# One round of lead for the u rows in a two-layer decoder trunk, fetched in pairs with the v rows

**Profile.** One profiled execution on the slowest core, in us unless ns is written; L12 is line 12 of the kernel. 1 busy time (PEld: TensorE's weight loads), 2 busy tenths in 40 slices (PEclk: granted clock), 3 DMA queues, 4 the chain that ended last, 5 costly groups with the idle time before them and its releaser, 6 DMA issues.

```text
span 1615.1 us, 18050 instructions
## 1 busy us (share of the span) xinstructions
PE 1096.4 (68%) x5265; PEld 611.2 (38%) x5265; DVE 1060.4 (66%) x2633; ACT 753.7 (47%) x2538; POOL 1029.0 (64%) x1030
## 2 busy tenths in 40 slices
PE   7986777786876577765667668786667746444445
PEld 7974454353453144422233335343225313111111
DVE  2658978665675895865575688675557596767442
ACT  2224446454436453365543643535543747444442
POOL 0006766766666775667765777567776777777772
PEclk9999898887898799977787789888889878667778
DMA  9878999999999999999999999999999999999997
GB/s 346 317 327 315 409 411 412 410 412 409 412 411 410 409 407 411 414 409 409 409 413 412 408 391 410 412 412 409 409 411 391 392 409 409 409 410 409 410 409 280
DMA packets 163299, 641.50 MB, mean 397 GB/s; under 512 B 18522, under 2 KB 18818, under 8 KB 151170
## 3 DMA queue, kind: packets, MB, share of 16 engines
q0 software_dynamic: 147456, 536.94, 83.6%
q1 hardware_dynamic: 15746, 103.43, 15.8%
HBM read 639.24 MB, written 1.05 MB: 396 GB/s over the span
## 4 chain that ended last, share of the span: by engine, by line
DMA 33%; PE 24%; POOL 22%; issue 9%; DVE 7%; ACT 4%; POOLq 0%; ACTq 0%; DVEq 0%; PEldq 0%
DMA v_ring<-in_v,idx_all 28%; PE acc L1617 11%; POOL u_ring L473 9%; POOL v_ring L473 9%; PE bank L1355 4%; DMA u_ring<-in_u,idx_all 4%; PE bank L1359 3%; DVE u_ring L967 2%; PE bank L1333 2%; POOL w_ring L473 2%; POOL arena L473 2%; PE bank L1567 2%; DMA arena<-in_v,idx_all 1%; ACT ez L1235 1%; ACT diag L1243 1%
## 5 line engine op out<-in xcount | busy, mean ns | idle before, releaser
L1617 PE MATMUL acc<-v_ring,diag 128*64 128x512 f32 x1536 | 462.1, 751 | 293.7 <-DMA v_ring<-in_v,idx_all 202.5
L473 POOL DMA_INDIRECT u_ring<-in_u,idx_all x448 | 457.5, 1021 | 278.6 <-issue 134.5
L473 POOL DMA_INDIRECT v_ring<-in_v,idx_all x448 | 449.4, 1003 | 239.0 <-PE acc L1617 121.3
L967 DVE SCALAR_TENSOR_TENSOR u_ring<-u_ring,xrep 128x1024 f32<-128x1024 f32 x336 | 397.7, 1225 | 274.1 <-DMA u_ring<-in_u,idx_all 269.2
L1617 PEld LDWEIGHTS acc<-v_ring,diag 128*64 128x64 f32 x1536 | 134.0, 169 | 598.2 <-issue 329.0
L1026 ACT ACTIVATE arena<-bank 128x512 f32<-128x512 f32 (+1 forms) x58 | 31.0, 552 | 366.5 <-PE bank L1355 185.9
L1238 ACT ACTIVATE act_w<-ez,gz 128x1 f32<-128x1 f32 x512 | 170.3, 380 | 8.5
L1235 ACT ACTIVATE ez<-zz,z 128x1 f32<-128x1 f32 x512 | 170.3, 379 | 8.6
L1230 ACT ACTIVATE zz<-z 128x2 f32<-128x2 f32 x256 | 49.9, 195 | 177.0 <-DVE u_ring L967 121.4
L1617 PE MATMUL acc<-arena,xrep 128*64 128x512 f32 x256 | 74.7, 739 | 82.2 <-DMA arena<-in_v,idx_all 78.2
L1617 PE MATMUL acc<-v_ring,xrep 128*64 128x512 f32 x256 | 72.6, 715 | 79.8 <-DMA v_ring<-in_v,idx_all 79.5
(11 more groups left out here) (179 smaller groups left out, 1395.2 us busy)
## 6 DMA issues: line engine op xcount, KB each, us to landing
w_ring<-in_wall SPq DMA_DIRECT2D x80, 1024.0 KB, 8.4
u_ring<-in_u,idx_all POOLq DMA_INDIRECT x448, 14.3
v_ring<-in_v,idx_all POOLq DMA_INDIRECT x448, 14.2
kept<-in_wall SPq DMA_DIRECT2D x6, 1024.0 KB, 12.7
u_ring<-in_wall SPq DMA_DIRECT2D x4, 1024.0 KB, 10.0
arena<-in_wall SPq DMA_DIRECT2D x3, 1024.0 KB, 10.7
h<-in_x SPq DMA_DIRECT2D x2, 512.0 KB, 8.6
xrep<-in_gains SPq DMA_DIRECT2D x2, 512.0 KB, 14.2
```

The source lines that it names most:

```text
L473: nc.gpsimd.indirect_dma_start(out=ring[:, r, :], out_offset=None, in_=table, in_offset=bass.IndirectOffsetOnAxis(ap=idx_all[:, at:at + 1] ...
L967: ins = V.scalar_tensor_tensor(out=ring[:, r, :], in0=ring[:, r, :], scalar=1.0, in1=token_rows(first + n)[r % PACK], op0=ALU.mult, op1=AL ...
L1617: ins = M(acc[half(r % PACK), s], diagonal((first + n) * RING + r), ring[:, r, s], start=False, stop=last and q + PACK == RING)
```

**Starting point.**

| what | value |
|---|---|
| time, median of 3 runs | 1618.24 us (1617.24 to 1619.3) |
| the profiled execution's own time | 1616.86 us |
| its span | 1615.1 us |
| busy: TensorE, VectorE, ScalarE, GpSimd | 68%, 66%, 47%, 64% |
| moved by DMA | 641.50 MB, mean 397 GB/s |
| of it by the queue of gathers | 536.94 MB |

**Reference program.**

```python
def peer(h, norm_g, w_q, sub_keys, u, v):
    ...
    xn = rmsnorm(h, norm_g).reshape(T, D)
    q = (xn @ w_q).reshape(T, PEER_HEADS, PEER_DKEY)
    s1 = jnp.einsum('thd,nd->thn', q[..., :half], sub_keys[0]).astype(jnp.float32)
    s2 = jnp.einsum('thd,nd->thn', q[..., half:], sub_keys[1]).astype(jnp.float32)
    ...
    experts = (e1 * N_KEYS + e2).reshape(T, PEER_HEADS * PEER_TOPK)
    gates = jax.nn.softmax(cs, axis=-1).reshape(T, PEER_HEADS * PEER_TOPK)

    def chunk(args):
        xc, ec, gc = args
        uc = jnp.take(u, ec, axis=0)
        z = jnp.einsum('td,ted->te', xc, uc).astype(jnp.float32)
        act = jax.nn.gelu(z) * gc
        vc = jnp.take(v, ec, axis=0)
        return jnp.einsum('te,ted->td', act.astype(vc.dtype), vc)
    ...
```

**Modification.** VectorE and ScalarE work round 0 first and then, before step n of a plan, round n+1 where they worked round n; TensorE keeps its order. GpSimd asks for a pair of `u` rows of round n, then a pair of `v` rows of round n-1, and so on; the last round's `v` rows come alone. The wait for indices counts a whole part of heads. ScalarE copies `acc` into `h` behind the first round of a phase and not ahead of it.

```diff
--- before.py
+++ after.py
@@ -65,6 +65,7 @@
 LENT_FIRST = W_KV
 GAINS = 1 + 1 + 3 * TILES
 EARLY_ROUNDS = 6
+LEAD = 1
 PAIRS = TILES * (LEVELS + 2 + NJH)
 SCORED = 5
 DIAGS, LAST_DIAGS = 10, 32
@@ -357,7 +358,7 @@
         def by_slot(a, heads):
             return a[:, 0:heads, :].rearrange("p n (q s) -> p n q s", s=PACK)
 
-        def run(rows_of, mixer, route, plans=PLANS):
+        def run(rows_of, mixer, route, plans=PLANS, lead=0):
 
             def side(phase):
                 yield from mixer(phase)
@@ -373,11 +374,16 @@
             late = side(0)
             while 0 not in parts:
                 step(late, 0)
+            def rows_at(n):
+                if n < PHASES * ROUNDS:
+                    rows_of(n // ROUNDS, n % ROUNDS, n % ROUNDS + 1)
+
+            for n in range(lead):
+                rows_at(n)
             for phase in range(PHASES):
                 following = side(phase + 1) if phase + 1 < PHASES else iter(())
-                plan = plans[phase]
-                for done, kinds in enumerate(plan):
-                    rows_of(phase, done, done + 1)
+                for done, kinds in enumerate((plans[phase] + [""] * ROUNDS)[0:ROUNDS]):
+                    rows_at(phase * ROUNDS + done + lead)
                     for kind in kinds:
                         if kind == "R":
                             next(parts[phase])
@@ -385,9 +391,6 @@
                             step(late, phase)
                         else:
                             step(following, phase + 1)
-                if len(plan) < ROUNDS:
-                    rows_of(phase, len(plan), ROUNDS - GROUPS)
-                    rows_of(phase, ROUNDS - GROUPS, ROUNDS)
                 assert next(late, "over") == "over" and next(parts[phase], None) is None
                 assert phase + 1 == PHASES or phase + 1 in parts
                 late = following
@@ -486,7 +489,8 @@
             def u_rows(n, pairs=range(HELD)):
                 ring, arrived, _ = u_place(n)
                 if n % GROUPS == 0 and pairs[0] == 0:
-                    pool.wait_ge(idx_ready, PACK * PACK * (n // GROUPS + 1))
+                    routed = next(first + heads for first, heads in PARTS if n // GROUPS % HEADS < first + heads)
+                    pool.wait_ge(idx_ready, PACK * PACK * (n // ROUNDS * HEADS + routed))
                 for r in range(pairs[0] * PACK, (pairs[-1] + 1) * PACK):
                     if n == 0:
                         lent_back(r // 2)
@@ -510,15 +514,11 @@
                     fetch(ring, arrived, v_d, n, r)
 
             u_rows(0)
-            v_rows(0)
-            for n in range(1, LAST):
-                u_rows(n)
-                v_rows(n)
-            u_rows(LAST)
-            for n in range(LAST, PHASES * ROUNDS):
-                if n + 1 < PHASES * ROUNDS:
-                    u_rows(n + 1)
-                v_rows(n)
+            for n in range(1, PHASES * ROUNDS):
+                for q in range(HELD):
+                    u_rows(n, (q,))
+                    v_rows(n - 1, (q,))
+            v_rows(PHASES * ROUNDS - 1)
 
 
         @block.vector
@@ -983,7 +983,7 @@
             level_buffers = ((qe, ke), (xn[:, :], raw))
             link(V.memset(ones[:, :], 1.0))
             dve.wait_ge(x_in, 16)
-            run(gather, mixer, route, DVE_PLANS)
+            run(gather, mixer, route, DVE_PLANS, LEAD)
 
 
         @block.scalar
@@ -1209,14 +1209,14 @@
 
                         act.wait_ge(u_used, HELD + SLOTS // PACK * phase)
                         tokens(phase, first + n)
+                    for q in range(HELD):
+                        pair_of(first + n, q)
                     if phase and lo + n == 0:
                         earlier = PHASE_OF[phase - 1][1]
                         act.wait_ge(acc_done, phase)
                         tick(A.activation(h[:, earlier, 0:512], acc[:, 0:512], ACT.Copy))
                         link(A.activation(h[:, earlier, 512:D], acc[:, 512:D], ACT.Copy))
                         act.sem_inc(acc_read, 1)
-                    for q in range(HELD):
-                        pair_of(first + n, q)
                     if first + n == EARLY_ROUNDS - 2:
                         tokens(phase, EARLY_ROUNDS)
 
@@ -1250,7 +1250,7 @@
             link(A.activation(warm[:, :], qe[:, 0:1], ACT.Exp))
             act.wait_ge(consts_in, 16 * EARLY)
             give(lbl[:, :, :], lbl[:, :, :], ACT.Exp)
-            run(gather, mixer, route)
+            run(gather, mixer, route, lead=LEAD)
 
 
         @block.tensor
```

**Effect.** The kernel now needs 3.2% more time.

The changed kernel takes 1668.88 us (median of 4 runs, 1666.17 to 1672.85) beside 1617.74 us for the kernel before in the same session: a ratio of 1.0316, with a 95% interval of 1.0294 to 1.0339. It is 51 us slower. Its profiled execution has a span of 1666.5 us.

What follows compares the result with a forecast made beforehand. Gathers were taken to bound the kernel from about 135 us to the end; 3 + 8.5 + 6 + 3 = 20 us, less some 6 us of dips and slack, gave about 12 us slower: 1630 us, range 1614 to 1647 us.

Steps and rivals of the forecast that it cites:

- 3 us at the start: Start, 136.6 us: GpSimd must wait for the first used pair of u, whose second row ends at 139.6 us; about 3 us.
- 8.5 us ahead of phase 3: Ahead of phase 3: first u rows wait for a weight buffer, v rows stand behind them; 8 to 9 us lost.
- 6 us ahead of phases 1 and 2: Before phases 1 and 2: last routing step and tokens' copies come after round 15, not round 14; 3 us each.
- 3 us for a full VectorE at the starts of phases: Starts of phases: VectorE is full there, charged with 3 us.
- 6 us of dips regained: Later dips of the transfer rate, together about 6 us in the kernel before; some 6 us taken off the sum.
- some slack: Slack the forecaster did not see, taken off the sum with the dips; no size of its own given.
- Only about 16 rows, 20 us, are then outstanding.: Before phases 1 and 2: rows outstanding during the last routing step and tokens' copies, where it was some 24.
- the 24 that the forecast took: Rows taken to be outstanding before phases 1 and 2 in the kernel before: some 24, against about 16 after.
- took the mixer's steps for covered: Steps inside phases: no charge in the sum; rival, 16 outstanding rows cover every step, near 1613 us, faster 0.16.

**Why the prediction was right in its direction and wrong in its size.**

Forecast were 1630 us, 1614 to 1647 us, and slower with a chance of 0.68. Slower was right; with 1668.9 us the loss is 51 us and not 12. The forecast was a sum: 3 us at the start, 8.5 us ahead of phase 3, 6 us ahead of phases 1 and 2 and 3 us for a full VectorE at the starts of phases, less 6 us of dips regained and some slack (the four terms give 20.5 us, which it rounded to 20). Below, "lost" is the time that windows of 27 us lose against 410 GB/s.

**The main cause.** Before, the 8 u rows of a round landed first, and then 8 v rows for 10 us (8 x 512 KB at 410 GB/s). VectorE worked its step in those 10 us, ahead of TensorE. In the kernel before it began such a step at 682 us and was through with it 4.62 us before the next u row landed:

```profile
698.72 1.23 DVE L967 SCALAR_TENSOR_TENSOR u_ring<-u_ring,xrep 128x1024 f32<-128x1024 f32 x1 [4.62 <-DMA u_ring<-in_u,idx_all]
```

With the lead VectorE comes to step n only after the u rows of round n+1, and with the pairs further u rows land every 5 us while it is still in the step. A step of 10 to 20 us then holds up the next request and all behind it: GpSimd had six waits of 10.3 to 16.0 us in phases 0 to 2, where its longest was 8.4 us. The waits use up the requests that are on the way, and behind them VectorE works the piled-up rows in one go, which slows requests from 0.94 us to as much as 2.00 us, so that the transfers run short for one to three windows of 27 us. The windows in and behind these six waits lost 45.6 us: some 23.6 us inside the phases and 22.1 us at the entries into phases 1 and 2.

That the landing order causes the part inside the phases was shown by asking for u rows a round ahead with the same lead, but in whole rounds (8 u rows, then 8 v rows): the windows inside the phases went back to 409 to 414 GB/s, and the time fell from 1668.9 to 1644.0 us. With the v rows of round 47 also asked for ahead of the u rows of round 48 it was 1631.7 us. That the slow requests are the other half was shown by letting VectorE only sum a row, with one operand in SBUF: 1645.1 us in the changed order, with the long waits still there. The two together were not tried. The lead with the old order of requests took 1665.9 us, because there TensorE stands in a step that VectorE comes to late (22.97 us in one case); the pairs without the lead took 1791.3 us. So it is neither part by itself but the point at which VectorE's step falls between landings. The change also moved ScalarE's copy of `acc` behind the first round of a phase; that was not varied alone. In the changed kernel's trace this copy comes at 546 us, after the wait ahead of phase 1 had ended at 536.6 us.

**"Only about 16 rows, 20 us, are then outstanding."** This is the step that failed. The forecast took 16 rows to be on the way after the change, and so charged only 3 us each ahead of phases 1 and 2 and nothing for the mixer's steps inside phases. Sixteen rows are the room in the rings, not what is on its way. In the changed kernel a new request between 186 and 1240 us found 5.7 others still on the way on average and never more than 14; in the kernel before it was 8.9 and at most 13, not the 24 that the forecast took. When GpSimd stopped for the six long waits 6 to 9 requests were on the way, and 0 to 5 when it went on.

The reason that was missing: a queue that a wait has used up hardly fills again. GpSimd needs 0.94 us for a request and 0.30 us to the next one, 1.24 us against the 1.28 us that the transfer takes. And beside VectorE working rows back to back a request took up to 2.00 us, so just when VectorE catches up after a step, requests are slower than transfers. A wait of 11.97 us that ended at 716 us cost nothing while it lasted (416 GB/s, with transfers of weights among them); the transfers fell to 273 GB/s between 741 and 753 us. The median request was 12 us on its way between 1020 and 1100 us, and 6.1 us between 1118 and 1200 us, behind a wait of 13.2 us. With VectorE reading one operand per row instead of two, the slow requests nearly vanished (mean 955 ns, from 1048) and 23.7 us of the 51 came back, though the long waits stayed. In the kernel before there were slow requests as well (mean 1021 ns for u rows), but with more requests on the way all short windows together lost 5.9 us.

The Trainium skill (SBUF — State Buffer, section "Who interferes with whom") states that a VectorE instruction with two inputs in SBUF contends with a GpSimd instruction that reads SBUF. The runs agree: the gathers, which read their indices from SBUF, took up to 2.00 us beside the product of two SBUF operands, and on average 947 and 940 ns in the two groups that only phase 3 has, where the token rows lie in PSUM.

**Steps inside the phases: not in the sum.** The forecast looked for places where nothing is outstanding at the start, between the phases and ahead of phase 3, and took the mixer's steps for covered. They lost 23.6 us: three steps of VectorE (0.9 us behind a wait of 14.6 us at 300 us, 6.4 us at 716 us, 8.4 us at 1118 us), and 7.9 us at 461 us where the engines wait in a ring. TensorE waited there for VectorE, VectorE for u rows, and GpSimd 16.0 us for TensorE; this was the one of the six waits that ended with nothing on the way:

```profile
449.52 1.22 DVE L967 SCALAR_TENSOR_TENSOR u_ring<-u_ring,xrep 128x1024 f32<-128x1024 f32 x1 [7.40 <-DMA u_ring<-in_u,idx_all]
...
452.61 6.75 PE L1333 MATMUL bank<-w_ring,xT 128*128 128x256 f32 x16 [6.55 <-DVEq L910]
...
461.51 1.24 POOL L476 DMA_INDIRECT v_ring<-in_v,idx_all  x1 [16.00 <-PE acc L1617]
```

**Into phases 1 and 2: the place was right, the size was not.** Forecast were 3 us each and 3 us for the full VectorE at the starts, 9 us; lost were 22.1 us, where the kernel before lost 2.2 us. The last routing step and the tokens' copies do come after round 15: GpSimd waited 10.3 us ahead of phase 1 and 12.0 us ahead of phase 2. But most of the loss came behind the waits, in windows of 346 to 370 GB/s. With one operand per row the waits were longer (14.3 and 12.4 us) and this part was only 6.8 us, so some 15 us of it are the slow requests, for which the forecast had no term. With whole rounds of requests 18.2 us were left, so it does not hang on the pairs. Whether it hangs on the lead stays open: neither whole rounds one ahead without the lead nor an earlier last routing step was tried.

**Ahead of phase 3: right, a little small.** The u rows of round 48 wait for a weight buffer with nothing asked for behind them; 8 to 9 us were forecast, the wait was 10.8 us and the window lost 12.8 us. Asking for the v rows of round 47 first gave back 12.3 us with whole rounds, but only 5.5 us with the pairs (1663.4 us, from runs that spread over 11 us).

**The start: right.** About 3 us were forecast, for the wait for the first used pair of u rows; the wait was 3.26 us and the window lost 3.3 us.

**"Less some 6 us of dips regained."** They were not: the window into phase 3, where the kernel before had its deepest dip, is now the deepest of the kernel. Only the end gave back 4.5 us, which the forecast did not name.

**What to carry to other kernels.**

When requests stand in one order, the cover is what is on its way when an engine turns away from them, not the room in the buffers; count it in the trace, from requests and landings. A stall need not cost anything while it lasts: here the bill came 25 us after a wait of 12 us, when the requests behind it were slower than the transfers. If issuing a transfer takes nearly as long as the transfer (1.24 against 1.28 us here), a queue that a stall has used up stays short, and the next disturbance finds it so. In this kernel an engine's long steps belonged into the time when rows for other engines land; interleaving the streams more finely, or working further ahead, took that time away from them.

**What the runs showed of the hardware.**

A gather request of GpSimd takes 0.94 us alone, and up to 2.00 us beside VectorE instructions that read two operands from SBUF back to back. Not every request beside such rows is slow, but of the 84 requests of the changed kernel that took over 1.5 us, 75 ran beside them. A request of 1.99 us and the 0.30 us to the next one together are as long as two such instructions from start to start (2 x 1.15 us). I had not expected this, nor that it is worth 24 us once the queue is short.
